# Attention scores two units ahead, weight pieces a unit later on VectorE, x moved 64 bytes against the weights, and 24 matmuls of ones at the start

### What does this kernel compute?

```python
xn = rmsnorm(h, norm_g)
aq, ak, av, agate, iq, ik, iw, cq, ckv, kr, bgate, mg = split_proj(xn @ w_in)   # 2048 x 9872
o_a = dsa_attend(...)          # 8 heads, keys chosen by a ReLU indexer and top-k
o_b = mla_attend(...)          # 8 heads, keys and values from a latent of 512 (w_uq, w_uk, w_uv)
y_a = (o_a * silu(agate)) @ w_o_a
y_b = (o_b * silu(bgate)) @ w_o_b
m = sigmoid(mg_a) * y_a + sigmoid(mg_b) * y_b
y = rmsnorm(h + m @ w_out, final_g)
```

### Which lines change?

Four edits.

1. **Scores two ahead** (`AHEAD = 2`). TensorE issues the scores of units 0 and 1 before the first turn, and in turn u those of u + 2. ScalarE and VectorE follow. `probs_a` and `probs_b`, and the small vectors of maxima and sums (now `small_u`), become three deep; in branch A the masked scores are written into `probs_a` and the exponential is taken in place, so `masked` goes. VectorE in branch A waits on `pt_ready` before it writes a masked tile.
2. **A unit later.** In turn u VectorE normalises unit u + 1, takes the maximum of u + 2, copies out u - 1, and only then does the pieces of weights and `merge_scaled` for the part of turn u - 2. ScalarE casts as before for turn u - 1, and takes `merge_tanh` for turn u - 3.
3. **Places.** `norm_g` (64 bytes) goes ahead of `x_hi`, and a part of `small_t` (64 bytes) between `x_lo` and `raw`. `x_hi` is now 69,696 bytes before `w_hi`, not 69,632. What lies behind `ones` and the rope table moves too: against the weights, modulo 128 bytes, x goes from 0 to 64, and everything in the arena (`og_hi`, `cq_hi`, `ckv_hi` and the attention's tiles) from 64 to 96.
4. **Matmuls of ones.** 24 float32 matmuls of `ones` by `ones`, 128 by 128, into PSUM bank 7, ahead of TensorE's first real one.

The diff, cut to its core:

```diff
+WARM = 24
+AHEAD = 2
...
-        (x_hi, x_lo, raw, w_hi, w_lo, ident, ones, rope_tab, norm_g, lora_g, small_t, x_rstd, o_base) = row(
+        (norm_g, x_hi, x_lo, small_t, raw, w_hi, w_lo, ident, ones, rope_tab, lora_g, small_u, x_rstd, o_base) = row(
...
-        mx, neg_mx, sum_p, inv_p = (small_t[:, 16 + 2 * i:18 + 2 * i] for i in range(4))
+        mx, neg_mx, sum_p, inv_p = (small_u[:, 3 * i:3 * i + 3] for i in range(4))
...
+            pe.wait_ge(ones_set, 1)
+            for n in range(WARM):
+                nc.tensor.matmul(ps[:, 7, 0:P], ones[:], ones[:], start=True, stop=True)
             for k in range(KD):
...
-                scores(first)
+                for u in range(first, first + AHEAD):
+                    scores(u)
                 for u in range(first, end):
                     fill(group, filling(u - first, end - first, filled))
-                    if u + 1 < end:
-                        scores(u + 1)
+                    if u + AHEAD < end:
+                        scores(u + AHEAD)
                     turn_probs(u)
                     if u > first:
                         values(u - 1)
...
-                if u >= 2:
-                    act.wait_ge(pt_ready, u - 1)
-                src = masked[:, u % 2, 0:nk] if branch == "A" else ps[:, 4 + u % 2, 0:nk]
+                if branch == "A":
+                    dst = src = probs_a[:, u % 3, 0:nk]
+                else:
+                    act.wait_ge(pt_ready, u - 2)
+                    dst, src = probs_b[:, u % 3, 0:nk], ps[:, 4 + u % 2, 0:nk]
...
+                    next_hi(group, part(u - first - 1))
+                    tanh_of(group, part(u - first - 3))
...
                 if branch == "A":
+                    if u >= 3:
+                        dve.wait_ge(pt_ready, u - 2)
-                    nc.vector.tensor_tensor_reduce(out=masked[:, i, 0:nk], in0=ps[:, bank, 0:nk], in1=work[:, kind, 0:nk],
+                    nc.vector.tensor_tensor_reduce(out=probs_a[:, i, 0:nk], in0=ps[:, bank, 0:nk], in1=work[:, kind, 0:nk],
...
-                row_max(first)
+                for u in range(first, first + AHEAD):
+                    row_max(u)
+                normalise(first)
                 for u in range(first, end):
-                    normalise(u)
                     if u + 1 < end:
-                        row_max(u + 1)
-                    after(group, filling(u - first - 1, end - first, filled))
+                        normalise(u + 1)
+                    if u + AHEAD < end:
+                        row_max(u + AHEAD)
+                    if u > first:
+                        copy_out(u - 1)
+                    after(group, filling(u - first - 2, end - first, filled))
                     if u - first in late:
                         late[u - first]()
-                    if u > first:
-                        copy_out(u - 1)
```

More of the change, by code:

```diff
@@ L250, in hybrid_layer @@
         assert d_end <= at_y
-        probs_a, masked, probs_ta, aq_t, ka_t, va_past, kv_tok, work, at_l = row(
-            at_y, ("probs_a", [P, 2, PAST + DEC]), ("masked", [P, 2, PAST + DEC]), ("probs_ta", [P, 2, 3, P]),
+        probs_a, probs_ta, aq_t, ka_t, va_past, kv_tok, work, at_l = row(
+            at_y, ("probs_a", [P, AHEAD + 2, PAST + DEC]), ("probs_ta", [P, 2, 3, P]),
             ("aq_t", [P, 8, NTOK]), ("ka_t", [P, A_KV, NKEY]), ("va_past", [P, 2, 256]), ("kv_tok", [P, 3, 512]),
@@ L639, in turn_probs @@
                 for j, (off, nk, _) in enumerate(KEY_TILES[UNITS[u][1]]):
-                    last = nc.tensor.transpose(ps[0:nk, 6, j * P:(j + 1) * P], probs[:, u % 2, off:off + nk], ident[:])
+                    last = nc.tensor.transpose(ps[0:nk, 6, j * P:(j + 1) * P], probs[:, u % 3, off:off + nk],
+                                               ident[:])
                 last.then_inc(pt_ready, 1)
@@ L961, in merge_tanh, with next_hi @@
                 nc.scalar.activation(tiles, tiles, ACT.Tanh, scale=0.5).then_inc(merge_done, 1)
-            def after(group, part):
+            def next_hi(group, part):
                 for i in part:
@@ L967, in after, with tanh_of @@
                         piece_hi(2 * steps_of(group) + i // KH + 4)
+            def tanh_of(group, part):
+                for i in part:
                     if i % (4 * KH) == 4 * KH - 1:
@@ L971, in attention, with part @@
             def attention(first, end, group, filled):
-                exponentials(first)
+                def part(turn):
+                    return filling(turn, end - first, filled)
+                for u in range(first, first + AHEAD):
+                    exponentials(u)
                 for u in range(first, end):
                     copy_turned(u)
-                    if u + 1 < end:
-                        exponentials(u + 1)
-                    after(group, filling(u - first - 1, end - first, filled))
+                    if u + AHEAD < end:
+                        exponentials(u + AHEAD)
+                    next_hi(group, part(u - first - 1))
+                    tanh_of(group, part(u - first - 3))
                 for turn in range(end - first - 1, end - first + 1):
-                    after(group, filling(turn, end - first, filled))
-            after(G_FILL_A, range(FILLED_A))
+                    next_hi(group, part(turn))
+                for turn in range(end - first - 3, end - first + 1):
+                    tanh_of(group, part(turn))
+            next_hi(G_FILL_A, range(FILLED_A))
             attention(0, N_A, G_FILL_A, FILLED_A)
@@ L1376, in attention @@
             def attention(first, end, group, filled, late):
-                row_max(first)
+                for u in range(first, first + AHEAD):
+                    row_max(u)
+                normalise(first)
                 for u in range(first, end):
-                    normalise(u)
                     if u + 1 < end:
-                        row_max(u + 1)
-                    after(group, filling(u - first - 1, end - first, filled))
+                        normalise(u + 1)
+                    if u + AHEAD < end:
+                        row_max(u + AHEAD)
+                    if u > first:
+                        copy_out(u - 1)
+                    after(group, filling(u - first - 2, end - first, filled))
                     if u - first in late:
                         late[u - first]()
-                    if u > first:
-                        copy_out(u - 1)
-                after(group, filling(end - first - 1, end - first, filled))
-                copy_out(end - 1)
-                after(group, filling(end - first, end - first, filled))
+                for turn in range(end - first - 2, end - first + 1):
+                    if turn == end - first:
+                        copy_out(end - 1)
+                    after(group, filling(turn, end - first, filled))
             after(G_FILL_A, range(FILLED_A))
```

26 lines of the change are left out of this document (13 added, 13 removed).

### What did one profiled run look like?

The page is one execution under the profiler, slowest core; times in us unless marked ns, Lnnn a source line. Parts: engine busy times, 40 slices in busy tenths (PEclk is TensorE's granted clock), DMA queues, the critical chain, the costliest instruction groups (busy, mean ns, idle before and its releaser), DMA issues.

```text
span 903.5 us, 15602 instructions
## 1 busy us (share of the span) xinstructions
PE 861.0 (95%) x6304; PEld 833.3 (92%) x6304; DVE 527.5 (58%) x860; ACT 367.7 (41%) x561; POOL 19.6 (2%) x38
## 2 busy tenths in 40 slices
PE   5999999999879999999989999999999999999993
PEld 5999889999868889788989999999999999999993
DVE  6697866799655552335455444455566666645543
ACT  7534544343434473023443333344443333343442
POOL 3100002000000000000000000000000000000000
PEclk9999999999999999999999999999999999999997
DMA  9936345444432351133236555455544554685402
GB/s 339 308 119 215 103 147 173 140 140 140 150 99 71 128 187 48 46 94 94 94 94 188 158 167 165 160 160 165 176 149 144 183 177 149 200 284 179 139 0 105
DMA packets 120306, 135.11 MB, mean 150 GB/s; under 512 B 2608, under 2 KB 115296, under 8 KB 119840
## 3 DMA queue, kind: packets, MB, share of 16 engines
q1 hardware_dynamic: 118368, 127.41, 44.7%
q0 software_dynamic: 1888, 7.01, 2.1%
HBM read 130.72 MB, written 3.69 MB: 149 GB/s over the span
## 4 chain that ended last, share of the span: by engine, by line
PE 82%; DVE 11%; ACT 4%; issue 2%; DMA 1%; DVEq 0%; ACTq 0%; POOL 0%; PEldq 0%; POOLq 0%
PE ps L458 25%; PE ps L460 24%; PE ps L459 24%; DVE w_lo L1111 4%; ACT w_hi L818 3%; PE ps L661 2%; PE ps L567 1%; PE ps L640 1%; PE ps L736 1%; PE ps L738 1%; PE ps L737 1%; PE ps L794 1%; ACT probs_a L939 1%; DMA norm_g_sb<-in_norm_g 1%; PE ps L628 0%
## 5 line engine op out<-in xcount | busy, mean ns | idle before, releaser
L458 PE MATMUL ps<-x_hi,w_hi 128*128 128x288 f32 x1504 | 453.1, 301 | 9.1 <-DVE x_lo L1131 9.1
L459 PE MATMUL ps<-x_lo,w_hi 128*128 128x288 f32 x1504 | 446.0, 297 | 0.0
L460 PE MATMUL ps<-x_hi,w_lo 128*128 128x288 f32 x1504 | 444.7, 296 | 0.0
L1111 DVE TENSOR_TENSOR w_lo<-raw,w_hi 128x1024 fp32r<-128x1024 f32 (+1 forms) x236 | 283.0, 1214 | 237.5 <-ACT w_hi L818 228.3
L818 ACT CAST w_hi<-raw 128x1024 fp32r<-128x1024 f32 (+1 forms) x232 | 240.0, 1040 | 352.4 <-PE ps L460 320.1
L458 PEld LDWEIGHTS ps<-x_hi,w_hi 128*128 128x128 f32 x1504 | 284.5, 189 | 14.6 <-DVE w_lo L1111 9.1
L460 PEld LDWEIGHTS ps<-x_hi,w_lo 128*128 128x128 f32 x1504 | 285.5, 190 | 0.0
L459 PEld LDWEIGHTS ps<-x_lo,w_hi 128*128 128x128 f32 x1504 | 285.0, 190 | 0.1
L459 PE MATMUL ps<-og_lo,w_hi 128*128 128x288 f32 x256 | 75.5, 295 | 0.0
L460 PE MATMUL ps<-og_hi,w_lo 128*128 128x288 f32 x256 | 75.5, 295 | 0.0
L458 PE MATMUL ps<-og_hi,w_hi 128*128 128x288 f32 x256 | 75.1, 293 | 0.0
(11 more groups left out here) (221 smaller groups left out, 730.7 us busy)
## 6 DMA issues: line engine op xcount, KB each, us to landing
raw<-in_w_in SPq DMA_DIRECT2D x76, 1024.0 KB, 5.2
raw<-in_w_out SPq DMA_DIRECT2D x16, 1024.0 KB, 5.3
raw<-in_w_o_a SPq DMA_DIRECT2D x8, 1024.0 KB, 5.3
raw<-in_w_o_b SPq DMA_DIRECT2D x8, 1024.0 KB, 5.4
raw<-in_w_uq SPq DMA_DIRECT2D x4, 768.0 KB, 4.6
x_t<-in_x_t SPq DMA_DIRECT2D x4, 576.0 KB, 7.9
raw<-in_w_small SPq DMA_DIRECT2D x4, 512.0 KB, 7.0
raw<-in_w_uk SPq DMA_DIRECT2D x2, 1024.0 KB, 5.6
```

What stands on the lines that cost most here:

```text
L458: nc.tensor.matmul(out, hi, x_h, start=first, stop=False)
L459: nc.tensor.matmul(out, hi, x_l, start=False, stop=False)
L460: return nc.tensor.matmul(out, lo, x_h, start=False, stop=last)
L1111: nc.vector.tensor_tensor(w_lo[:, step % 2, cols], raw[:, step % RAW, cols], w_hi[:, step % 2, cols].bitcast(F32), ALU.subtract).then_inc( ...
```

### What were the times without the change?

| | |
|---|---|
| median of 3 runs | 905.08 us (904.67 to 905.57) |
| the profiled execution | 905.28 us, its span 903.5 us |
| TensorE busy | 861.0 us, 95% of the span, 6304 instructions |
| VectorE busy | 527.5 us, 58% |
| ScalarE busy | 367.7 us, 41% |
| DMA | 135.11 MB, 150 GB/s on average |
| granted TensorE clock, mean | 0.99 of full speed |

### What was predicted before the run?

TensorE, busy 95% of the span, was taken as the bound, leaving waits, start and matmul spacing to win: 17.4 (waits) + 2.4 (ones) + 3.9 (places) = 23.7 us, giving 881.4 us, range 877.5 to 888.5.

### What happened to the run time?

The edit saved 2.9% of the run time.

| | before | after |
|---|---|---|
| median of 4 runs each | 905.33 us (904.67 to 906.35) | 878.96 us (878.42 to 879.66) |
| ratio | | 0.9708, interval 0.9691 to 0.9725 |
| the profiled execution | 905.28 us, span 903.5 | 879.66 us, span 877.5 |
| granted TensorE clock in attention A, B | 1.00, 0.96 | 0.97, 0.98 |

The change is 2.9% faster, 26.4 us by the medians; 881.4 was forecast, inside a range of 877.5 to 888.5.

The account below looks back on a forecast made before the run.

Parts of the forecast that it names:

- ones: At TensorE's start: 24 matmuls of ones warm the clock before the first real matmul, 2.4 us gained, at best 2.56.
- places: Triples of x: moving x to 64 modulo 128 bytes against the weights shrinks each from 400 to 396.6 ns, 3.9 us net.
- waits in A: Attention A: of 14.0 us waiting for normalised probabilities, 2.6 stay at the first turn, less 0.4 of later scores: 11.8 gained.
- waits in B: Attention B: TensorE's waits for normalised probabilities, taken as 6.0 us, all go; its first turn shows no load wait.
- stray waits: Attention turns behind the first: 0.4 us taken off the gain for waits that might remain there.
- VectorE's early stretch: VectorE's run from 44 us: if it doesn't move, the start's gain returns as a wait at 66 us, 883.6; chance 0.06.
- stays at full: Attention A: the clock stays at full despite mostly the same small matmuls as B and waits of up to 2.6 us.
- A granted clock below 1 in A: Attention A: a sign named beforehand that would show the prediction wrong; no size given.
- Lagging pieces can't hold up TensorE.: Attentions: four pieces in flight, each lasting over 4 us, cover a turn's delay; otherwise 3.4 us at each attention's end.
- Places do nothing: Rival on x and og: their spacings differ for another reason, such as PSUM bank order; 885.3 us, at worst 886.5; chance 0.12.
- the wait moves: Rival in the attentions: copy, piece and merge still precede normalise in VectorE's list, half of 17.4 us stays, 890.1; chance 0.10.
- The falls of the clock: Rival in the attentions: closer small matmuls drop the clock every turn, 36 times at 1.7 us, 939 us; chance 0.03.

### Why was the prediction right?

**The sum** was 23.7 us; by the spans of the two profiles it was 26.0 (25.6 by the times of the profiled executions, 26.4 by the medians). Term by term, the leads at the stages less 1.0 ns for each of x's matmuls inside them:

| term | predicted | measured |
|---|---|---|
| ones | 2.4 | 2.4 |
| places | 3.9 | 4.6 |
| waits in A | 11.8 | 10.5 |
| waits in B | 6.0 | 8.4 |
| stray waits | -0.4 | 0 |

**Ones.** The lead at w_in is 2.53 us, 0.1 of it from the places. The working held, too: I had the ones done at 9.1 us, and they were at 8.67; their clock rose 4.3 us after the first, where I had taken 5.8. What set the first real matmul was x_lo, with a wait of 0.51 us. In the other kernels with the same ones they took 6.97 to 8.13 us and were done by 9.15 at the latest.

**Places.** x went from 133.24 to 132.25 ns, 3.0 ns a triple where I had 3.4, and 1504 triples of it are 4.5 us, not 5.1; ckv's shorter matmuls add 0.1. Undoing it cost 4.6 by the medians. Two more steps were mis-sized, the other way: next to nothing was lost at the attentions or in VectorE's early stretch (I took off 0.8), and og at 96 bytes cost nothing (I took off 0.4). That the term came within 0.7 us is in part these errors cancelling. The rule of the Trainium skill ("TensorE: Matmul & The Clock Gate", Part 2, step 1), two independent read ports, would have given 0; the runs do not agree with what I drew from it, since moving the weights alone by 64 bytes changes the spacing.

**Waits in A.** All but the first turn's went. I kept 2.6 less 0.4 of it; it kept 2.23 us, as 1.48 and 0.75, since the second unit's scores now wait for the same late maxima. What I did not have is a fall of the clock behind it: 1.4 us, which is the difference between 11.8 and 10.5. I had argued that A "stays at full" through waits of 2.6 us; it did in seven of the ten profiles with such a wait, before among them, but not in this execution. A granted clock below 1 in A was one of the signs that I had named for being wrong, and it came, at 0.97.

**Waits in B.** I took 6.0 from the middle of 4.6 and 7.5. One of two falls of the clock went, 1.3 us of the 2.4 that I was short. The price of a fall was 1.7 in the prediction and is 1.25 to 1.4. The remaining 1.1 us lies inside the two readings of the waits.

**The step that was wrong** without harm to the sum is who does it. I gave the gain to the further turn of TensorE's lead and treated the copy's new place and the lag as details. Scores two ahead alone bring 8.7 of 20.0 us (6.2 of 20.1 with the falls taken out) and leave 10.0 us of waits for the copy; the new order of VectorE's list alone brings 20.1 (18.8). That the sum held all the same is luck in this sense: the three parts were changed together.

**"Lagging pieces can't hold up TensorE."** They did not, but not because "a turn's delay is covered". The narrowest piece of B, VectorE and TensorE's timelines:

```profile
442.82 1.21 DVE L1130 TENSOR_TENSOR w_lo<-raw,w_hi 128x1024 fp32r<-128x1024 f32 x1
```

```profile
444.12 0.37 PE L461 MATMUL ps<-x_hi,w_hi 128*128 128x288 f32 x1
```

It is done at 444.03 and used at 444.12: 0.1 us, where before none in B came with less than 3.2 to spare. The margin at 66 us, now 63.69, went from 0.33 to 0.12 us by the ends of the single instructions (I had 0.37, from a row of two), 0.2 less, as forecast.

**Rivals.** "Places do nothing" and "the wait moves" are both false for this change; but the second is what scores two ahead alone does, in the place where I had put it, VectorE's copy, piece and merge. VectorE's early stretch did not take the start's gain: 2.53 us of lead at w_in are 3.86 at A's first scores. The falls of the clock stayed two, not 36.

### What carries over to other kernels?

When an engine waits for an entry deep in another's list, look at which entry of that list waits itself: here a piece waited for its cast, and each thing behind it, normalise or copy, became TensorE's wait in turn. Bring what others wait for ahead of what waits, and measure each part alone: two of three parts may do nearly the same work, and the one that adds little, here the lag beside the lead (about 1 us), still eats margin. Before comparing two profiles to a microsecond, count the falls of the clock in each. A long row of tiny matmuls was worth breaking up here with large ones that must run anyway.

### What did the runs show of the hardware?

- The spacing of back-to-back fp32r matmuls of 288 columns went with the distance in SBUF between the moving operand and the weights, modulo 128 bytes: 133.2 to 133.6 ns at 0 and 32, 132.2 at 64 and 96. At 272 columns it was 127.2 to 127.3 ns at 0 and 124.8 to 125.6 at 32, 64 and 96. The same distances gave the same spacings with the weights at other addresses.
- Falls of the clock in branch B, 3.4 us long (one of 6.8) and at half the full clock, began between 0.8 us before and 1.2 us after the end of a row of 24 matmuls of 32 columns in which TensorE is never idle: 11 falls at 20 rows in ten profiles, at 1.25 us each. With two triples of 288 columns between the heads there was none in two profiles. A fall in A, in three of ten profiles whose first turn waits, cost 1.4 us.
- From the first matmul of the execution to full-speed spacing it took 5.8 us before, 3.4 without the ones, and 2.9 to 5.3 in ten kernels with the ones. The granted clock in the profile's rows reads 1.00 in these stretches (before, from 9.12 to 14.90 us), so only the spacing shows it.
